# Input projection and recurrence of a two-block model: other order of the first loads, a low part in halves, two masks on another engine

## What was changed

In `phase_in`, on SP, chunk 0 waits for both tiles of tokens, chunk 1 for the arrival of chunk 0, chunk 2 for that of chunk 1; `c_2` moves behind gain and shift. GpSimd's loads of `rel` wait for the arrival of chunk 3. The low part of chunk 0 is made in two halves (`split_low_half`, line 188, which the second part of the model had already), the second after the first pair of tokens; a semaphore `first_low` serves both places. In `phase_recur` the masks of levels 6 and 7 become plain copies of blocks (two of 32 partitions, one of 64) on ScalarE, between its `Exp` operations.

```diff
--- before.py
+++ after.py
@@ -238,7 +238,10 @@
 def multiply_cols(c, pe, n, slot, k0, banks, first, last, xh=None, xl=None, turn=None, ready=(1, 2, 3, 4), half=None):
 
     xh, xl = xh or c.xth, xl or c.xtl
-    pe.wait_ge(half or c.low_ready, 1 if half else n + 1)
+    if half is None:
+        pe.wait_ge(c.low_ready, n + 1)
+    else:
+        pe.wait_ge(c.first_low, half)
     for k in range(CK):
         if half is not None and k == CK // 2:
             pe.wait_ge(c.low_ready, n + 1)
@@ -498,6 +501,7 @@
     ident_step = c.sem("ident_step")
     normed = c.sem("normed")
     cols_turned = c.sem("in_cols_turned")
+    c.first_low = c.sem("first_low")
     evacuated = c.sem("in_evacuated")
     gates_ready = c.gates_ready = c.sem("gates_ready")
     kinds = "TTNTTNNNNN"
@@ -542,14 +546,16 @@
 
 
             for n in range(LOADED):
-                if n == 1:
-                    sp.wait_ge(x_loaded[TT - 1], 16)
+                if n == 0:
+                    for m in range(TT):
+                        sp.wait_ge(x_loaded[m], 16)
+                if n in (1, 2):
+                    sp.wait_ge(c.arrived[n - 1], 16)
                 if n == RING:
                     sp.wait_ge(c.xl_ready, KT // 2)
                     for row, name in ((gain, "ln_in_g"), (shift, "ln_in_b")):
                         sp.dma_start(row[:, :], d[name].partition_broadcast(P)).then_inc(norm_loaded, 16)
-                if n == 2:
-
+                if n == RING:
                     sp.wait_ge(c.rs_ready, 1)
                     with nc.allow_non_contiguous_dma(reason="1024 numbers, once"):
                         sp.dma_start(cv[:, :], d["c_2"][0].rearrange("(k p) -> p k", p=P)).then_inc(c_loaded, 16)
@@ -601,6 +607,7 @@
             done(pool.tensor_copy(rel_back[:, 0:511], rel_wide[:, 510::-1]))
             pool.dma_start(rel_rows[:, 0:511], rel_back[:, 0:511]).then_inc(rel_stored, 16)
             pool.wait_ge(rel_stored, 16)
+            pool.wait_ge(c.arrived[RING - 1], 16)
             for h in range(HB):
                 for m in range(TT):
                     pool.dma_start(c.rel[:, h, m, :], bass.AP(tensor=rel_rows.tensor, offset=h * 512 + m * P,
@@ -676,8 +683,10 @@
             for m in range(TT):
                 dve.tensor_scalar(c.x[:, m], c.x[:, m], c.mv[:, m, 0:1], c.rs[:, m:m + 1], ALU.subtract, ALU.mult
                                   ).then_inc(normed, 1)
-            split_low(c, dve, W, 0)
+            split_low_half(c, dve, W, 0, c.first_low)
             for b in range(KT // 2):
+                if b == 1:
+                    split_low_half(c, dve, W, 1, c.low_ready)
                 if b == 2:
                     split_low(c, dve, W + 1, 1)
                 dve.wait_ge(c.xh_ready, b + 1)
@@ -775,9 +784,12 @@
                     pe.wait_ge(evacuated, p - 1)
                 for h in range(2):
                     n = 2 * p + h
-                    (multiply_cols if kinds[p] == "T" else multiply_rows)(
-                        c, pe, W + n, n % RING, h * CK, c.bank[p % 2 * 2:p % 2 * 2 + 2], h == 0, h == 1,
-                        turn=0 if p == 0 else None)
+                    if p == 0:
+                        multiply_cols(c, pe, W + n, n % RING, h * CK, c.bank[0:2], h == 0, h == 1, turn=0,
+                                      half=1 if h == 0 else None)
+                    else:
+                        (multiply_cols if kinds[p] == "T" else multiply_rows)(
+                            c, pe, W + n, n % RING, h * CK, c.bank[p % 2 * 2:p % 2 * 2 + 2], h == 0, h == 1)
                 for m in range(given_last(p - 1) // PANEL, given_last(p) // PANEL):
                     pe.wait_ge(c.given_taken, PANEL * m + PANEL)
                     if m == 0:
@@ -2072,6 +2084,7 @@
 
 
 WIDTHS = (0, 1, 2, 4, 8, 16, 32, 64, 128)
+BLOCK_LEVELS = (6, 7)
 
 
 def halves(t, w):
@@ -2152,7 +2165,6 @@
     ring = c.moe_ring
 
     entry = ab_entry(c)
-    first_low = c.sem("first_low")
 
     def panel_banks(p):
         at = 2 - p % 2 * 2
@@ -2321,7 +2333,7 @@
             gain_dve(c, dve, 0, 0)
             dve.sem_inc(c.moe_summed, 2)
             diag_tile_dve(c, dve, FIRST_RMS, 0)
-            split_low_half(c, dve, W, 0, first_low)
+            split_low_half(c, dve, W, 0, c.first_low)
             rms_tile_dve(c, dve, 1, 2)
             diag_tile_dve(c, dve, FIRST_RMS + 1, 1)
             halve_pairs_dve(c, dve, entry, slice(0, 3))
@@ -2400,7 +2412,7 @@
                     n = W + 2 * p + h
                     if p == 0:
                         multiply_cols(c, pe, n, n % RING, h * CK, panel_banks(p), h == 0, h == 1, turn=entry.turn,
-                                      ready=BOTH_TILES, half=first_low if h == 0 else None)
+                                      ready=BOTH_TILES, half=2 if h == 0 else None)
                     else:
                         (multiply_cols if kinds[p] == "T" else multiply_rows)(
                             c, pe, n, n % RING, h * CK, panel_banks(p), h == 0, h == 1)
@@ -2444,8 +2456,22 @@
         @block.scalar
         def _(act):
             mod_bias_load(c, act, part)
+            def keep_blocks(l):
+
+                w = WIDTHS[l]
+                act.wait_ge(c.paired, l + 1)
+                act.wait_ge(masked, l)
+                for at in range(0, P, 2 * w):
+                    x = act.activation(
+                        c.h[at:at + w, 0].rearrange("p (n t) -> p n t", n=8)[:, :, at + w:at + 2 * w],
+                        c.psum[at:at + w, 2 * (l % 2):2 * (l % 2) + 2, :].rearrange("p b (n t) -> p (b n) t", t=P)[
+                            :, :, at + w:at + 2 * w], ACT.Copy)
+                x.then_inc(masked, 1)
+
             for l in range(3, levels):
                 decay_act(c, act, l)
+                if l - 1 in BLOCK_LEVELS:
+                    keep_blocks(l - 1)
             mod_passed(c, act, c.high_ready, part)
             act.activation(c.xth[:, 0:4, :], c.ya[:, :, :], ACT.Copy).then_inc(ya_split, 1)
             for n in range(AHEAD):
@@ -2475,6 +2501,7 @@
             def mask(l):
                 dve.wait_ge(c.paired, l + 1)
                 if l == levels - 1:
+                    dve.wait_ge(masked, l)
                     dve.tensor_copy(c.h[:, 1, 0:512], c.bank[2 * (l % 2)]).then_inc(masked, 1)
                     return
                 m = c.ident[:, :] if l == 0 else c.level_mask[:, l - 1]
@@ -2495,7 +2522,7 @@
                     scale_dve(c, dve, s - 1)
                 if s == 1:
                     mask(0)
-                if s >= 3:
+                if s >= 3 and s - 2 not in BLOCK_LEVELS:
                     mask(s - 2)
             dve.wait_ge(ya_split, 1)
             dve.tensor_tensor(c.xtl[:, 0:4, :], c.ya[:, :, :], c.xth[:, 0:4, :].bitcast(F32), ALU.subtract
```

## What the kernel has to compute

```python
def layer_norm(x, g, b):
    ...
    y = (xf - mu) * lax.rsqrt(var + LN_EPS) * g.astype(jnp.float32) + b.astype(jnp.float32)
...
    h = layer_norm(x, ln_in_g, ln_in_b)        # the whole first block works on it
...
    proj = h @ w_in                            # 1024 x 5120, ten panels of 512 columns
...
def chunk_band_attention(q, k, v, rel_bias):
    ...
    bias = rel_bias.astype(jnp.float32)[:, jnp.clip(rel, -REL_CLIP, REL_CLIP) + REL_CLIP]
...
def hgrn2_chunkwise(q, k, v, log_f):
    """S_t = diag(f_t) S_{t-1} + k_t v_t^T, o_t = S_t^T q_t."""
```

## Baseline

| | us |
|---|---|
| three runs | 1848.11, 1847.04, 1847.23 (median 1847.23) |
| the profiled execution, its own time | 1847.14 |
| its span in the trace | 1845.4 |
| TensorE busy | 1743.0 (94%) |
| VectorE busy | 799.8 (43%) |
| ScalarE busy | 504.1 (27%) |
| GpSimd busy | 88.7 (5%) |

### Its profile

One profiled execution on the slowest core, in us unless ns is written; L12 is line 12 of the kernel. 1 busy time (PEld: TensorE's weight loads), 2 busy tenths in 40 slices (PEclk: granted clock), 3 DMA queues, 4 the chain that ended last, 5 costly groups with the idle time before them and its releaser, 6 DMA issues. The chain is left out here.

```text
span 1845.4 us, 23805 instructions
## 1 busy us (share of the span) xinstructions
PE 1743.0 (94%) x9717; PEld 1066.1 (58%) x9718; DVE 799.8 (43%) x1123; ACT 504.1 (27%) x648; POOL 88.7 (5%) x101
## 2 busy tenths in 40 slices
PE   6999999999999989999899989899899999999999
PEld 6874764333433323333233323597799988568998
DVE  6878652212211212121121212566864467766454
ACT  4325411000010000001000000434644454555442
POOL 7400000000000000000000000202000000000000
PEclk9999999999999999999999999999999999999999
DMA  9779899999999999999999999864465545776551
GB/s 302 284 263 320 294 401 427 427 428 428 427 427 427 428 427 429 427 428 428 427 428 428 427 428 427 318 211 165 160 229 186 192 147 184 275 273 206 190 193 49
DMA packets 134512, 598.12 MB, mean 324 GB/s; under 512 B 17472, under 2 KB 17632, under 8 KB 109584
## 3 DMA queue, kind: packets, MB, share of 16 engines
q1 hardware_dynamic: 126336, 589.35, 80.7%
q10 hardware_dynamic: 7280, 5.25, 1.0%
q0 software_dynamic: 800, 2.11, 0.4%
HBM read 595.58 MB, written 1.11 MB: 323 GB/s over the span
## 5 line engine op out<-in xcount | busy, mean ns | idle before, releaser
L175 DVE TENSOR_TENSOR wl<-raw,wh 128x2048 fp32r<-128x2048 f32 x125 | 284.7, 2308 | 78.8 <-ACT wh L169 78.6
L169 ACT ACTIVATE wh<-raw 128x2048 fp32r<-128x2048 f32 x126 | 237.0, 1914 | 161.0 <-PE banks L217 101.7
L1532 DVE COPY hid<-banks 128x512 f32<-128x512 f32 x32 | 22.1, 692 | 509.9 <-PE banks L1479 509.9
L252 PE MATMUL banks<-xth,wh 128*128 128x256 f32 x800 | 224.7, 281 | 4.5 <-DVE xtl L690 3.6
L252 PE MATMUL banks<-xtl,wh 128*128 128x256 f32 x800 | 224.2, 280 | 0.0
L252 PE MATMUL banks<-xth,wl 128*128 128x256 f32 x800 | 224.1, 280 | 0.0
L1479 PE MATMUL banks<-moe_halves,xs 128*64 128x512 f32 x832 | 188.1, 597 | 10.5 <-DMA moe_halves<-in_w_exp_in 10.5
L252 PEld LDWEIGHTS banks<-xth,wh 128*128 128x128 f32 x800 | 151.0, 189 | 5.5 <-issue 4.6
L252 PEld LDWEIGHTS banks<-xth,wl 128*128 128x128 f32 x800 | 150.9, 189 | 0.0
L252 PEld LDWEIGHTS banks<-xtl,wh 128*128 128x128 f32 x800 | 150.6, 188 | 0.3
L1479 PEld LDWEIGHTS banks<-moe_halves,xs 128*64 128x64 f32 x832 | 56.4, 137 | 127.9 <-issue 100.3
(11 more groups left out here) (408 smaller groups left out, 2327.6 us busy)
## 6 DMA issues: line engine op xcount, KB each, us to landing
moe_halves<-in_w_exp_in SPq DMA_DIRECT2D x52, 2048.0 KB, 42.1
raw<-in_mlp_w SPq DMA_DIRECT2D x64, 1024.0 KB, 6.0
moe_left<-in_w_exp_in SPq DMA_DIRECT2D x26, 2048.0 KB, 41.2
raw<-in_w_exp_in SPq DMA_DIRECT2D x25, 2048.0 KB, 43.4
moe_halves<-in_w_exp_out SPq DMA_DIRECT2D x24, 2048.0 KB, 44.6
raw<-in_ada_w SPq DMA_DIRECT2D x38, 1024.0 KB, 6.9
moe_gates<-in_w_exp_in SPq DMA_DIRECT2D x13, 2048.0 KB, 41.6
raw<-in_w_exp_out SPq DMA_DIRECT2D x13, 2048.0 KB, 44.5
```

The costliest lines, as they stand in the source:

```text
L169: act.activation(c.wh[:, slot], c.raw[:, slot], ACT.Copy).then_inc(c.high_ready, 1)
L175: dve.tensor_tensor(c.wl[:, slot], c.raw[:, slot], c.wh[:, slot].bitcast(F32), ALU.subtract).then_inc(c.low_ready, 1)
L252: mm = pe.matmul(out, w[:, slot, k, cols], x[:, k0 + k, :], start=first and k == 0 and j == 0 and b % 2 == 0, stop=last and k == CK - 1 an ...
L1532: dve.tensor_copy(c.hid[:, 1, :], c.bank[hid_banks(c, par) + 1]).then_inc(it.up_kept, 1)
```

## Measured

Run time stayed within half a per cent, up by 0.45%.

The changed kernel took 1855.42 us, median of five runs (1853.61 to 1857.32), against 1847.23 for the kernel before (1847.04 to 1848.11): 8.2 us slower, a ratio of 1.0045 with a 95% interval of 1.0034 to 1.0056. The prediction was 1853.7 with a range of 1850.0 to 1857.0. In a second set of runs it was 1853.94 against 1846.79, ratio 1.004 (1.0024 to 1.0055). So the direction and the range hold, and the size was put 1.7 us too low against the first set (8.2 measured, 6.5 forecast); in the second the difference is 7.1.

What follows compares the result with a forecast made beforehand. TensorE was taken to bound the input projection, its weight chain only 0.42 us ahead; a late chunk 4 adds 6.5 us to the 1845.4 span, 1851.9, plus 1.7 over span, 1853.6, put at 1853.7 against the median; range 1850.0 to 1857.0.

Steps and rivals of the forecast that it cites:

- The bound: Input projection: TensorE bounds; the chain from chunk 4's landing to chunk 6's low part leads by only 0.42 us.
- Front of the queue: SP's first loads: chunks 0 to 2 each issued alone land after 5.1 us, each wait exposing 2.4 us.
- Halves of chunk 0: VectorE's low part of chunk 0: a half takes 1.22 us against 2.29, TensorE starts near 19.25 instead of 19.67.
- Where chunk 4 lands: Input projection's loads: chunk 4 lands at 44.0 instead of 37.11, between bounds of 42 and 47.2.
- the sum: Bytes ahead of chunk 4's end: 4.2 MB from about 30 us, plus 1 us for two small loads; 43.5 at 336 GB/s.
- What it costs: Input projection: TensorE idles 4.8 us before chunk 4, chunk 6 starts at 61.6 instead of 55.09, +6.5 us.
- the clock adds: Rival, TensorE after its stall: half clock paid after chunk 6, worth 1.7 us, total 1855.4; chance 0.05.
- GpSimd's end: Second given chunk, gated by GpSimd's last `rel` addition: issued at 84.8, covered by 2.5 us; without cover +4.0.
- the rival: GpSimd's gate alone decides: chunk 4 lands by 41, given sum costs +1.5 to +4.0, total 1849 to 1851.3; chance 0.14.
- Recurrence: Masks of levels 6 and 7 moved to ScalarE: gain 0; possibly up to 0.7 gained or 0.3 lost.
- Not slower: Rival, input projection: chunk 4 lands as early as now, TensorE keeps its 0.4 us, total 1845 to 1847; chance 0.06.
- faster by the masks: Rival, recurrence and front: both masks and the front on the path, 2.7+2.1, total 1842.4; chance 0.03.

Runs made afterwards that it cites:

- recombined: Kernel before plus high and low part of chunk 0 in halves, chunks 4 and 5 ahead of gain and shift, small loads ahead of chunk 8: 1845.51 against 1846.41, ratio 0.9997.

## Looking back

### Why the prediction was right, and where it was off

| step | predicted | profile | second profile |
|---|---|---|---|
| chunks 0 to 3 land | 14.25, 19.35, 24.45, 27.15 | 14.46, 19.62, 25.07, 27.71 | 14.1, 19.3, 24.4, 27.1 |
| first product | 19.25 | 19.40 | 19.08 |
| gain is issued | 27.7 | 27.52 | 27.21 |
| chunk 4 is issued | 29.4 | 30.94 | 31.25 |
| chunk 4 lands | 44.0 (42 to 47.2) | 46.62 | 45.57 |
| TensorE idle before it | 4.8 | 7.41 | 7.20 |
| low part of chunk 6 ready | 61.6 | 63.48 | 62.41 |
| chunk 6 starts, against before | +6.5 | +8.71 | +8.61 |
| second given chunk issued | 84.8 | 84.38 | 81.17 |
| recurrence | 0 | 0 | |

*The bound.* Right. The lead of 0.42 us in the earlier trace rows was the whole reserve, and a late chunk 4 was paid for: it landed 9.51 us later and chunk 6 started 8.71 later.

*Front of the queue.* Right to 0.6 us: 5.1 us for each lone chunk. That this price holds only with an empty queue was not said, and the kernel with the serial waits alone shows it: 11.0 us for chunk 1 beside `rel`.

*Halves of chunk 0.* Right: TensorE started 0.3 us sooner, and the stall swallowed it. Alone they show no gain in the median.

*Where chunk 4 lands.* The step that was off by size: 1.6 to 2.6 us late, inside its bounds. The term that failed is the one for the two loads of 1024 single numbers, 1 us in the sum. Moved away, chunk 4 lands 2.6 to 4.2 us sooner, at 42.4 to 43.0, which is the sum without them (42.5). In bytes: the sum had 336 GB/s from 30 us on, and the changed kernel moved 233 to 309 from 30 to 44. A part of it is SP's own queue: the issues of shift, `c_2` and the norm column ended at 30.9, not 29.4.

*What it costs.* The sum said +6.5, the medians +8.2 and +7.2, the two pairs of profiles +8.7 and +8.6 at chunk 6. Landing was 2.6 (1.6) late. The chain from landing to the low part of chunk 6 came out at 16.9 us instead of 17.56, as VectorE's addition of the shift took 2.58 us and not 3.27; the sum had held these operations constant although it moved GpSimd's work beside them. And the clock: the prediction had it fall in the stall and called it hidden by 2.1 us. In the first profile it was nearly so. At the full clock chunks 4 and 5 would have ended at 51.17+11.20 = 62.4; they ended at 63.80, 0.3 us after the low part was there. In the second it was not hidden, and added some 1.9. So the rival "the clock adds" happened in part in one profile of two, and not as a separate case.

*GpSimd's end.* Right, 84.38 against 84.8 (81.17 in the second profile, inside the 5 us that the prediction allowed below), and covered: the sum was there at 95.57 and TensorE took it at 97.71. The kernel with `rel` behind chunk 7 shows the rival as well: without the stall before chunk 4 the same gate opens too late, 2.15 us of idle and a half clock. It was never a case beside the chain, but the next one behind it.

*Recurrence.* Right, and for the reason given: TensorE's pairs have their scales in both orders, and the masks lie in time that VectorE and ScalarE had free.

*The rivals.* "Not slower" and "faster by the masks" fell with the landing at 46.6 and with the masks alone. What I had not listed is that the parts don't add up: GpSimd's wait alone costs 6.0, the serial waits alone 7.7, both together 7 to 8 by the medians. Nor does the record isolate what the serial waits cost once `rel` is out of the way: a kernel with `rel` behind chunk 7 and GpSimd's ramp left where it was wasn't run.

### What to carry to other kernels

Read how large the lead of a prefetch chain is where it is smallest (here 0.42 us) before anything is put into the queue ahead of it: every transfer that is moved from an early, crowded moment to a later one passes in front of something that is wanted at once. Serial waits on a queue are cheap only while no other queue has work for the same DMA engines, and removing one late load mostly makes the next one the late one, so price a reordered queue to the end of the chain and not to its first arrival. A gain at the start counts only if each engine behind it can follow: halves of chunk 0 alone gave nothing measurable; halves of chunks 0 and 1, with the first loads left early, gave 1.3 us at the edge of what these runs can tell, and which of its parts gave it stays open. And compare the pace as well as the waits: the slow stretch behind the start was anything from none to 28 products long, and two profiles whose first products are 0.64 us apart (17.79 recombined, 18.43 with the masks) end the projection together (136.56, 136.62).

### What the runs showed of the hardware that I had not expected

- An issue on SP can last. The norm column's took 12.60 us at 30.73 with chunks, `c_2` and `rel` outstanding, and 3.81 to 5.81 in the three kernels that issue it ahead of chunk 8, 0.84 in the changed kernel; what stood behind it waited. The trace doesn't say which resource was full.
- 2048 single numbers hold the DMA engines for about 2 us at 55 GB/s without `rel` in the other queue, an estimate from one window; beside another queue's loads their landing went from 5.5 to between 10 and 14 us after the issue.
- The same 50 us of TensorE work, without idle and with the full clock granted, ran in two paces, 443 or 427 products, by the execution and not by the kernel: four of fourteen profiles have the fast one.
- VectorE's low part and GpSimd's elementwise work stretch one another, 1.22 to 2.32 us and 1.49 to 2.34 us for the same operations, and gain and shift took 2.29 us each with GpSimd idle against up to 3.38. An experiment that moves GpSimd's work moves VectorE's times with it.
